# Attention encoder in fp32 on one core: scores and one transpose stand earlier in the per-head order, and the gate's multiply moves from GpSimd to VectorE

## The chip, the cores and the metric

The program runs on 1 core of one Trainium2 chip. A core has a matrix engine (TensorE, PE in the profile, with its weight loads as PEld), a vector engine (VectorE, DVE), an engine for functions (ScalarE, ACT), GpSimd (POOL) and a queue engine that issues transfers (SyncE, SP). Each engine runs its own instructions in the order in which they are written; engines wait for each other by semaphores. The metric is the device time of one execution in microseconds (us).

## The reference, cut to what matters

Two requests of 512 tokens and 1024 features go through two layers and a last norm. The change touches only the first layer, the dilated attention with 8 heads of 128 features:

```python
proj = h @ w_in                       # per group g (3 of them): q, k, v; and one gate
s = q @ k.T * scale + alibi + mask    # groups with dilation 1, 4 and 16
lse = logsumexp(s);  p = exp(s - lse);  o = p @ v
wts = softmax over the three groups of lse
o = sum over the groups of wts * o
y = o * silu(gate)
return y @ w_out
```

Everything is fp32. The kernel splits each fp32 operand of a matmul into a high part and a low part and adds three products (`SPLIT_PRODUCT`).

## The kernel before, in words

`stage_a` does the first layer, one head after the other; heads 1 to 6 are a loop, head 0 and head 7 are written out. `stage_b_in` and `stage_b_heads` do the second layer and are not touched.

**Pairs and products.** A head has ten blocks of weights (three q, three k, three v, one gate), taken as five pairs (`PAIRS`; pair 0 is q0 and k0, pair 1 is q1 and k1, pair 2 is q2 and k2, pair 3 is v2 and the gate, pair 4 is v0 and v1). A pair is a product of a 2x2 by a 2x2 matrix of blocks, done with seven products by Winograd's scheme. They run on PE in the order p1, p6, p2, p7, p5, p4, p3, each with 12 matmuls of 128x512 (L1080). Each product has its own weight: the raw quarters a11, a12, a22 and the sums s1 to s4. So a head is 35 products.

**What stands around a product.** VectorE makes the sums of weights of the next pair (`mix`, L806), splits off the low part of a11, s2 and a12 (`split` of VectorE, L787), and adds up the products' results out of PSUM (`combine`, L841: u2, u3, c22, c21, c12). ScalarE makes the high parts (L622, and L672 for q and k). GpSimd makes the low parts of the other weights (L530) and of q and k (`take`, L546, three for a pair: c22, c21, c12), and multiplies the gate (L557). SyncE fetches the next pair's quarters (L448).

**The attention of the head** runs between the products. `score` on PE multiplies q by k: in kind s0 (six matmuls, L1165) and in s1 and s2 (eight, L1171 and L1173). Score 0 of a kind waits for the low part of c21, that is for the second `take` of its pair, which has to follow c21 on VectorE and the high part on ScalarE. The values and the probabilities are transposed on PE (`turn`, L1091), and each of them is taken by ScalarE (L699) and then by VectorE (L939).

**The gate.** `gating` on VectorE turns exp(-gate) into 1/(1+exp(-gate)): an addition (L854) and a reciprocal (L855); GpSimd then multiplies by the gate (L557). It is done for the two requests, `gate1` then `gate0`, in pair 4.

**The order.** All of it is written out by hand. `beside(r)` says for pair r which steps of the attention come behind each product, and `pair_steps` which steps of the pair itself: each engine goes through the same list and does the steps that are its own. `last_pair` adds to the last pair of head 7 the fetches and the splits of the output weights and of the stored heads (`fetch`, `group`; ScalarE L695, then GpSimd L535 for groups 1, 3, 5, 7, 6 and VectorE L944 for 0, 2, 4), and `TAIL` is the order behind it: the probabilities of head 7 turned and weighed beside the output product (`part`, L1194).

What a step waits for on PE:

```python
if p == "p6": pe.wait_ge(combined, combined_no(h, r - 1, "c21") + 1)   # and for w_split["s2"]
elif p == "p7": pe.wait_ge(combined, combined_no(h, r, "u2") + 1)
...
elif s[1:] == (2, 1):                                                  # the turn of v2, request 1
    src = part2
    pe.wait_ge(combined, combined_no(h, 3, "c12") + 1)
...
pe.wait_ge(qk_lo, low_no(h, r, "c12" if b else "c21") + 1)             # a score
```

The split of s2 on VectorE waits in turn for the sum s4, since s4 is made from s2.

Of the kernel before, what the change touches and what calls it, by code (L numbers as in the profile page):

```python
# [12 lines left out]
ALU = mybir.AluOpType  # L13
# [80 lines left out]
def beside(r):  # L94
# [15 lines left out]
            "p3": []},  # L110
        2: {"p1": [("score", "s1", 0), ("score", "s1", 1)],
# [13 lines left out]
        4: {"p1": [("gate", 1), ("weights", 0)],  # L125
            "p6": [("gate", 0), ("v_turn", 2, 1), ("weights", 1)],
# [9 lines left out]
def pair_steps(r, order):  # L136
    w, extra = r + 1, beside(r)
# [9 lines left out]
        "p3": [("sum", r, "c12"), ("mix", w, "s4"), ("lo", w, "s2"), ("lo", w, "a12"), ("take", r, "c12")],  # L147
# [39 lines left out]
def last_pair():  # L187
    after = {"p1": [("fetch", 0)], "p6": [("fetch", 1)], "p2": [("fetch", 2), ("fetch", 7)],
             "p7": [("fetch", 3), ("group", 0)], "p5": [("fetch", 4), ("group", 1)],
             "p4": [("fetch", 5), ("group", 2)], "p3": []}  # L190
    out = []
    for s in pair_steps(NPAIR - 1, PRODUCTS):
# [12 lines left out]
TAIL = [("late",), ("turn", 0, 0), ("turn", 0, 1), ("fetch", 6), ("part", 0, 0), ("part", 1, 0), ("group", 3),  # L205
        ("weigh", 0, 0), ("turn", 0, 2), ("part", 2, 0), ("group", 4), ("weigh", 0, 1), ("turn", 0, 3), ("part", 3, 0), ("weigh", 0, 2), ("turn", 1, 0),
        ("part", 4, 0), ("weigh", 0, 3), ("gated", 0), ("own", 0), ("turn", 1, 1), ("group", 5), ("part", 0, 1), ("part", 1, 1),
# [81 lines left out]
def stage_a(nc, io, X, after, ident, minus_half, x_loaded, x_at):  # L289


    with ExitStack() as ctx:
# [96 lines left out]
        chained = sem("chained")  # L389
# [116 lines left out]
        def _(pool):  # L506
# [41 lines left out]
            def body(h, steps):  # L548
                for s in steps:
                    if s[0] == "lo" and s[2] not in BY_VECTOR:  # L550
                        split(h, s[1], s[2])
                    elif s[0] == "take" and s[1] < 3:
                        take(h, s[1], s[2])
                    elif s[0] == "gate":
                        e, g = gate_e[:, s[1], :], gate[:, s[1], :]
                        pool.wait_ge(chained, h * len(CHAIN) + CHAIN.index(f"gate{s[1]}b") + 1)
                        pool.tensor_tensor(g, g, e, ALU.mult).then_inc(gate_ready, 1)  # L557
                    elif s[0] == "group" and s[1] in GROUPS_BY[0]:
                        split_group(s[1])
# [201 lines left out]
        def _(dve):  # L761
# [1687 lines left out]
```

## Time and profile before

| | |
|---|---|
| median of 3 runs | 1736.49 us (1735.51 to 1737.28) |
| the profiled execution | 1735.51 us |
| its span, first to last instruction | 1733.7 us |
| PE busy | 1635.9 us (94%) |
| VectorE busy | 1288.4 us (74%) |
| ScalarE busy | 860.6 us (50%) |
| GpSimd busy | 744.8 us (43%) |
| mean granted TensorE clock | 0.985 |

The profiled execution is the fastest of the three; 1.8 us of it lie outside the span. A busy PE is one on which a matmul is in flight; matmuls overlap, so a matmul that "took" 0.39 us is followed by the next after 0.23 us. All times within the trace are counted from the start of the span. Head 3, which the rows below show, is an ordinary pass of the loop.

### The profile page before, as it was taken

To read this page: it belongs to the slowest core of one execution; us is meant where nothing else is said; L and a number is where in the kernel's file an instruction comes from. 1 tells how busy PE (TensorE), PEld (TensorE's weight loads), DVE (VectorE), ACT (ScalarE), POOL (GpSimd) and SP (SyncE) were. 2 spreads that over 40 slices of the span, in tenths; PEclk is the share of its full clock that TensorE was granted. 3 is DMA by queue.
4 is the path that set the end of the run, shared out by engine and by line. 5 is a ranking of instruction groups with operands and counts; after the bars stand their busy time and mean duration, and the time that the engine had idled before them with its cause. 6 is when DMAs were issued, how large, how long until landed. Compare 5 with 4: busy or idle time off the path is not lost. (4 is left out here: it accounts for less than half of the span.)

```text
span 1733.7 us, 26134 instructions
## 1 busy us (share of the span) xinstructions
PE 1635.9 (94%) x8288; PEld 1370.1 (79%) x8288; DVE 1288.4 (74%) x2177; ACT 860.6 (50%) x1791; POOL 744.8 (43%) x571
## 2 busy tenths in 40 slices
PE   3899999999999999999999989999998999999995
PEld 2787887877878878878878778789886888888884
DVE  4678687687786796785876861143997988888998
ACT  4445444444353453453454452132317877777775
POOL 5443343332332433423423332021217777777772
PEclk8999999999999999999999999989999999999998
DMA  4111111111111111111111161021101000000002
GB/s 151 42 52 43 56 62 49 42 60 43 60 43 48 54 60 53 41 57 54 60 49 38 53 226 49 11 84 37 55 0 32 18 27 27 27 27 27 4 9 115
DMA packets 39720, 88.76 MB, mean 51 GB/s; under 512 B 4592, under 2 KB 4720, under 8 KB 39408
## 3 DMA queue, kind: packets, MB, share of 16 engines
q1 hardware_dynamic: 39664, 88.04, 14.9%
q8 instruction: 32, 0.52, 0.1%
q14 instruction: 24, 0.20, 0.0%
HBM read 80.16 MB, written 7.86 MB: 51 GB/s over the span
## 5 line engine op out<-in xcount | busy, mean ns | idle before, releaser
L1080 PE MATMUL bankA<-hT_t,w_high 128*128 128x512 f32 x1280 | 405.7, 398 | 20.4 <-DVE w_low L787 12.9
L530 POOL TENSOR_TENSOR w_low<-w_low_raw,w_high 128x512 fp32r<-128x512 f32 x120 | 168.6, 1420 | 421.7 <-ACT w_high L622 421.7
L1080 PE MATMUL bankA<-hT_b,w_high 128*128 128x512 f32 x960 | 304.9, 399 | 14.2 <-DVE w_low L787 7.2
L1080 PEld LDWEIGHTS bankA<-hT_t,w_high 128*128 128x128 f32 x1280 | 233.1, 189 | 71.4 <-issue 15.5
L1080 PE MATMUL bankA<-hT_t,w_low 128*128 128x512 f32 x640 | 250.5, 391 | 0.0
L1080 PEld LDWEIGHTS bankA<-hT_b,w_high 128*128 128x128 f32 x960 | 175.9, 190 | 47.6 <-DVE w_low L787 12.5
L841 DVE TENSOR_TENSOR part<-bankA,part 128x512 f32<-128x512 f32 x176 | 120.3, 684 | 107.9 <-PE bankA L1080 107.7
L622 ACT ACTIVATE w_high<-w_low_raw 128x512 fp32r<-128x512 f32 x240 | 143.1, 622 | 94.4 <-PE bankA L1080 59.5
L1080 PE MATMUL bankA<-hT_b,w_low 128*128 128x512 f32 x480 | 188.6, 393 | 0.0
L546 POOL TENSOR_TENSOR qk<-part,qk 128x512 fp32r<-128x512 f32 x72 | 105.9, 1470 | 143.3 <-ACT qk L672 143.3
L787 DVE TENSOR_TENSOR w_low<-w_low_raw,w_high 128x512 fp32r<-128x512 f32 x120 | 137.0, 1168 | 8.6 <-POOL w_low_raw L524 4.4
L1080 PEld LDWEIGHTS bankA<-hT_t,w_low 128*128 128x128 f32 x640 | 120.6, 188 | 26.6
L1950 POOL TENSOR_TENSOR probb<-probb,inv 128x512 f32<-128x512 f32 x96 | 100.6, 1048 | 41.2 <-DVE inv L2132 35.1
L939 DVE TENSOR_TENSOR store<-bankA,store 128x512 fp32r<-128x512 f32 x112 | 76.0, 683 | 56.8 <-ACT store L699 56.0
L1080 PEld LDWEIGHTS bankA<-hT_b,w_low 128*128 128x128 f32 x480 | 91.0, 190 | 20.0
L672 ACT ACTIVATE qk<-part 128x512 fp32r<-128x512 f32 x72 | 45.5, 632 | 118.0 <-DVE part L841 118.0
L699 ACT ACTIVATE store<-bankA 128x512 fp32r<-128x512 f32 x112 | 65.6, 591 | 63.7 <-PE bankA L1091 63.2
L2136 DVE TENSOR_TENSOR pTbl<-bankB,pTbh 128x512 fp32r<-128x512 f32 x128 | 86.7, 685 | 13.2 <-ACT pTbh L2050 11.6
L806 DVE TENSOR_TENSOR w_low_raw<-w_low_raw 128x512 f32<-128x512 f32 x117 | 89.8, 767 | 6.4 <-issue 5.0
L680 ACT ACTIVATE X<-X,negmax 128x256 f32<-128x256 f32 x128 | 63.5, 497 | 61.8 <-DVE negmax L909 61.6
L2039 ACT ACTIVATE probb<-bankB,negmaxb 128x512 f32<-128x512 f32 x128 | 87.6, 688 | 8.2 <-DVE negmaxb L2121 7.0
L2050 ACT ACTIVATE pTbh<-bankB 128x512 fp32r<-128x512 f32 x128 | 75.3, 596 | 28.8 <-PE bankB L2249 28.0
(258 smaller groups left out, 3823.1 us busy)
## 6 DMA issues: line engine op xcount, KB each, us to landing
w_low_raw<-a_w_in SPq DMA_DIRECT2D x120, 256.0 KB, 2.9
w_late<-a_w_in SPq DMA_DIRECT2D x40, 256.0 KB, 2.6
X<-x_prompt SPq DMA_DIRECT2D x8, 512.0 KB, 7.7
X<-x_sample SPq DMA_DIRECT2D x8, 512.0 KB, 7.7
bias<-alibi SPq DMA_DIRECT2D x8, 512.0 KB, 3.9
gateT<-b_w_gate SPq DMA_DIRECT2D x8, 512.0 KB, 4.0
raw_o<-b_w_out SPq DMA_DIRECT2D x16, 256.0 KB, 2.7
y_heads<-gate SPq DMA_DIRECT2D x14, 256.0 KB, 2.1
```

Source lines behind the costliest of these rows:

```text
L530: pool.tensor_tensor(weight(LO, w), raw(w), weight(HI, w), ALU.subtract).then_inc(w_split[w], 1)
L546: pool.tensor_tensor(lo, src, hi, ALU.subtract).then_inc(qk_lo, 1)
L622: act.activation(weight(HI, w), raw(w), ACT.Copy).then_inc(w_hi[w], 1)
L787: dve.tensor_tensor(weight(LO, w), raw(w), weight(HI, w), ALU.subtract).then_inc(w_split[w], 1)
L806: dve.tensor_tensor(raw(w), raw(one), raw(two), op).then_inc(mixed, 1)
L841: dve.tensor_tensor(dst, ps, add, ALU.add).then_inc(combined, 1)
L939: dve.tensor_tensor(dst, turn_ps[turn_slot(s)][:, :], hi, ALU.subtract).then_inc(turn_taken, 1)
L1080: ins = pe.matmul(ps[:, :], weight(a, w)[:, k * P:(k + 1) * P], tokens(c, o, k), start=(fresh and i == 0), stop=(i == last), skip_group_ch ...
L1950: pool.tensor_tensor(tile, tile, inv[:, u, t:t + 1].to_broadcast([P, S]), ALU.mult).then_inc(prob_ready, 1)
L2039: act.activation(prob[:, u % 2, t, :], ps[:, :], ACT.Exp, bias=negmax[:, u, t:t + 1], accum_out=total[:, u, t:t + 1]).then_inc(ring_taken[ ...
L2050: act.activation(pT[HI][:, kb % 2, :], turn_ps[turning(p, s)[1]][:, :], ACT.Copy).then_inc(turn_hi, 1)
L2136: dve.tensor_tensor(pT[LO][:, kb % 2, :], turn_ps[turning(p, s)[1]][:, :], pT[HI][:, kb % 2, :], ALU.subtract).then_inc(turn_taken, 1)
```

## The change

1. **The scores 0 and 1 of s1 and of s2** stood behind p1 of the following pair. They now stand behind p3 of their own pair, ahead of that p1. The maximum over the first request of the dilated scores (`("max", 1, 0)`) goes with s2, and its exponential (`("exp", 1, 0)`) moves from p6 to p1 of pair 3.
2. **The turn of v2 for request 1** (`("v_turn", 2, 1)`) stood behind p6 of pair 4, and on VectorE behind both gates. It now stands behind p1 and ahead of both.
3. **In every p3** the combination c12 stood ahead of the sum s4 and of the low part of s2. It now stands behind these two.
4. **The gate's multiply** moves from GpSimd to VectorE, right behind each reciprocal.
5. **At the end of head 7** the splits of groups 3 and 4 move from `TAIL` to the end of the last pair, ahead of the late turn and the first turns of probabilities; group 5 moves a little forward.

```diff
-            "p3": []},
-        2: {"p1": [("score", "s1", 0), ("score", "s1", 1)],
+            "p3": [("score", "s1", 0), ("score", "s1", 1)]},
+        2: {"p1": [],
...
-        3: {"p1": [("score", "s2", 0), ("score", "s2", 1), ("max", 1, 0)],
-            "p6": [("score", "s2", 2), ("score", "s2", 3), ("exp", 1, 0), ("max", 1, 1)],
+            "p3": [("score", "s2", 0), ("score", "s2", 1), ("max", 1, 0)]},
+        3: {"p1": [("exp", 1, 0)],
+            "p6": [("score", "s2", 2), ("score", "s2", 3), ("max", 1, 1)],
...
-        4: {"p1": [("gate", 1), ("weights", 0)],
-            "p6": [("gate", 0), ("v_turn", 2, 1), ("weights", 1)],
+        4: {"p1": [("v_turn", 2, 1), ("gate", 1), ("weights", 0)],
+            "p6": [("gate", 0), ("weights", 1)],
...
-        "p3": [("sum", r, "c12"), ("mix", w, "s4"), ("lo", w, "s2"), ("lo", w, "a12"), ("take", r, "c12")],
+        "p3": [("mix", w, "s4"), ("lo", w, "s2"), ("sum", r, "c12"), ("lo", w, "a12"), ("take", r, "c12")],
...
-             "p4": [("fetch", 5), ("group", 2)], "p3": []}
+             "p4": [("fetch", 5), ("group", 2)], "p3": [("group", 3), ("group", 4)]}
...
-                    elif s[0] == "gate":
-                        e, g = gate_e[:, s[1], :], gate[:, s[1], :]
-                        pool.wait_ge(chained, h * len(CHAIN) + CHAIN.index(f"gate{s[1]}b") + 1)
-                        pool.tensor_tensor(g, g, e, ALU.mult).then_inc(gate_ready, 1)
...
             def gating(h, b):
-                e = gate_e[:, b, :]
+                e, g = gate_e[:, b, :], gate[:, b, :]
                 dve.wait_ge(gate_exp, h * 2 + 2 - b)
                 chain(dve.tensor_scalar(e, e, 1.0, None, ALU.add), h, f"gate{b}a")
-                dve.reciprocal(e, e).then_inc(chained, 1)
+                chain(dve.reciprocal(e, e), h, f"gate{b}b")
+                dve.tensor_tensor(g, g, e, ALU.mult).then_inc(gate_ready, 1)
```

**PE, from pair 1 to pair 2 of a loop head.** `hT_b_84` are the tokens of p3, `hT_b_78` those of p1; the rows with `qk` are the score. Before:

```order
L1080 MATMUL bankA<-hT_b_84,w_low 128x512
L1080 MATMUL bankA<-hT_b_78,w_high 128x512 x2
L1080 MATMUL bankA<-hT_b_78,w_low 128x512
L1080 MATMUL bankA<-hT_b_78,w_high 128x512 x2
L1080 MATMUL bankA<-hT_b_78,w_low 128x512
L1080 MATMUL bankA<-hT_b_78,w_high 128x512 x2
L1080 MATMUL bankA<-hT_b_78,w_low 128x512
L1080 MATMUL bankA<-hT_b_78,w_high 128x512 x2
L1080 MATMUL bankA<-hT_b_78,w_low 128x512
L1171 MATMUL bankA<-qk 128x256
L1173 MATMUL bankA<-qk 128x128
```

And now (the lines of the new file are 3 lower here):

```order
L1077 MATMUL bankA<-hT_b_84,w_low 128x512
L1168 MATMUL bankA<-qk 128x256
L1170 MATMUL bankA<-qk 128x128
L1168 MATMUL bankA<-qk 128x256
L1170 MATMUL bankA<-qk 128x128
L1168 MATMUL bankA<-qk 128x256
L1170 MATMUL bankA<-qk 128x128
L1168 MATMUL bankA<-qk 128x256
L1170 MATMUL bankA<-qk 128x128
L1077 MATMUL bankA<-hT_b_78,w_high 128x512 x2
```

The first score of s1 has moved from behind the whole of p1 to right behind p3; pair 2 to pair 3 reads the same.

**PE, around p1 and p6 of pair 4 of a loop head.** `hT_t_79` are the tokens of p6, `hT_b_80` those of p2, and `part` is the buffer of c12, so the row with `ident,part` is the turn of v2. Before:

```order
L1080 MATMUL bankA<-hT_b_78,w_low 128x512
L1063 REGISTER_ALU
L1080 MATMUL bankA<-hT_t_79,w_high 128x512 x2
L1080 MATMUL bankA<-hT_t_79,w_low 128x512
L1080 MATMUL bankA<-hT_t_79,w_high 128x512 x2
L1080 MATMUL bankA<-hT_t_79,w_low 128x512
L1080 MATMUL bankA<-hT_t_79,w_high 128x512 x2
L1080 MATMUL bankA<-hT_t_79,w_low 128x512
L1080 MATMUL bankA<-hT_t_79,w_high 128x512 x2
L1080 MATMUL bankA<-hT_t_79,w_low 128x512
L1104 REGISTER_ALU
L1091 MATMUL bankA<-ident,part 128x128 x4
```

And now:

```order
L1077 MATMUL bankA<-hT_b_78,w_low 128x512
L1101 REGISTER_ALU
L1088 MATMUL bankA<-ident,part 128x128 x4
L1060 REGISTER_ALU
L1077 MATMUL bankA<-hT_t_79,w_high 128x512 x2
```

The turn, which waits for c12, now stands between p1 and p6.

**VectorE, from pair 3 to pair 4** (of head 0, where no register rows stand between; the loop has the same order). `wt_blk` is the last step of the joint softmax, `bankA,part` a combination, `w_low_raw<-w_low_raw` a sum of weights, `store<-bankA,store` the take of a turn. Before:

```order
L934 COPY wt_blk<-wt 32x2 x16
L841 TENSOR_TENSOR part<-bankA,part 128x512
L806 TENSOR_TENSOR w_low_raw<-w_low_raw 128x512
L787 TENSOR_TENSOR w_low<-w_low_raw,w_high 128x512 x2
L854 TENSOR_SCALAR store_raw<-store_raw 128x512
L855 RECIPROCAL store_raw<-store_raw 128x512
L841 TENSOR_TENSOR part<-bankA,part 128x512
L854 TENSOR_SCALAR store_raw<-store_raw 128x512
L855 RECIPROCAL store_raw<-store_raw 128x512
L939 TENSOR_TENSOR store<-bankA,store 128x512
L841 TENSOR_TENSOR part<-bankA,part 128x512
```

And now:

```order
L931 COPY wt_blk<-wt 32x2 x16
L802 TENSOR_TENSOR w_low_raw<-w_low_raw 128x512
L783 TENSOR_TENSOR w_low<-w_low_raw,w_high 128x512
L837 TENSOR_TENSOR part<-bankA,part 128x512
L783 TENSOR_TENSOR w_low<-w_low_raw,w_high 128x512
L936 TENSOR_TENSOR store<-bankA,store 128x512
L850 TENSOR_SCALAR store_raw<-store_raw 128x512
L851 RECIPROCAL store_raw<-store_raw 128x512
L852 TENSOR_TENSOR gate<-gate,store_raw 128x512
L837 TENSOR_TENSOR part<-bankA,part 128x512
L850 TENSOR_SCALAR store_raw<-store_raw 128x512
L851 RECIPROCAL store_raw<-store_raw 128x512
```

c12 (the first combination) stands behind s4 and s2; the take of the turn and a multiply stand ahead of u2 (the second combination), and a second multiply stands behind the second reciprocal.

## Rows read from the trace of the kernel before

**Rows 1.** The page, part 5: the costliest group; busy, mean ns, idle before it.

```profile
L1080 PE MATMUL bankA<-hT_t,w_high 128*128 128x512 f32 x1280 | 405.7, 398 | 20.4 <-DVE w_low L787 12.9
```

**Rows 2.** Timeline, PE, first p1 matmuls of pair 2 (head 3): start, length, count, [idle before].

```profile
462.03 0.39 PE L1080 MATMUL bankA<-hT_b,w_low 128*128 128x512 f32 x1
462.26 0.62 PE L1080 MATMUL bankA<-hT_b,w_high 128*128 128x512 f32 x2
```

**Rows 3.** Timeline, PE, head 3: the first matmuls of p6 and of p7, pair 4.

```profile
509.42 0.73 PE L1080 MATMUL bankA<-hT_t,w_high 128*128 128x512 f32 x2 [1.57 <-DVE w_low L787]
...
516.41 0.72 PE L1080 MATMUL bankA<-hT_t,w_high 128*128 128x512 f32 x2 [0.77 <-DVE part L841]
```

**Rows 4.** Timeline, VectorE, head 3, u3 of pair 3, and from c12 of pair 3 into pair 4.

```profile
496.52 0.69 DVE L841 TENSOR_TENSOR part<-bankA,part 128x512 f32<-128x512 f32 x1 [1.64 <-PE bankA L1080]
...
507.27 0.69 DVE L841 TENSOR_TENSOR part<-bankA,part 128x512 f32<-128x512 f32 x1
507.88 0.68 DVE L806 TENSOR_TENSOR w_low_raw<-w_low_raw 128x512 f32<-128x512 f32 x1
508.60 2.38 DVE L787 TENSOR_TENSOR w_low<-w_low_raw,w_high 128x512 fp32r<-128x512 f32 x2
510.90 1.52 DVE L854 TENSOR_SCALAR store_raw<-store_raw 128x512 f32<-128x512 f32 x1
512.46 3.35 DVE L855 RECIPROCAL store_raw<-store_raw 128x512 f32<-128x512 f32 x1
515.73 0.63 DVE L841 TENSOR_TENSOR part<-bankA,part 128x512 f32<-128x512 f32 x1
516.27 1.18 DVE L854 TENSOR_SCALAR store_raw<-store_raw 128x512 f32<-128x512 f32 x1
```

**Rows 5.** Timeline, GpSimd, pair 4 of head 3.

```profile
509.08 3.06 POOL L530 TENSOR_TENSOR w_low<-w_low_raw,w_high 128x512 fp32r<-128x512 f32 x2 [10.12 <-ACT w_high L622]
515.89 1.28 POOL L557 TENSOR_TENSOR gate<-gate,store_raw 128x512 f32<-128x512 f32 x1 [3.75 <-DVE store_raw L855]
```

**Rows 6.** Timeline, VectorE and GpSimd, pair 1 of head 3: a11, c21 and c21's low part.

```profile
459.17 1.67 DVE L787 TENSOR_TENSOR w_low<-w_low_raw,w_high 128x512 fp32r<-128x512 f32 x1
460.76 0.68 DVE L841 TENSOR_TENSOR part<-bankA,part 128x512 f32<-128x512 f32 x1
...
462.18 1.30 POOL L546 TENSOR_TENSOR qk<-part,qk 128x512 fp32r<-128x512 f32 x1 [1.89 <-ACT qk L672]
```

**Rows 7.** Timeline, head 0, pair 0, whose score stands behind p3 already.

```profile
72.72 1.27 POOL L546 TENSOR_TENSOR qk<-part,qk 128x512 fp32r<-128x512 f32 x1 [5.56 <-ACT qk L672]
...
74.14 0.95 PE L1165 MATMUL bankA<-qk 128*128 128x256 f32 x6 [1.42 <-POOL qk L546]
```

**Rows 8.** Timeline: that place in head 0, pair 1, and in head 7, pair 2.

```profile
96.04 1.30 POOL L546 TENSOR_TENSOR qk<-part,qk 128x512 fp32r<-128x512 f32 x1 [1.89 <-ACT qk L672]
...
96.21 0.62 PE L1080 MATMUL bankA<-hT_b,w_high 128*128 128x512 f32 x2
...
970.22 1.30 POOL L546 TENSOR_TENSOR qk<-part,qk 128x512 fp32r<-128x512 f32 x1 [1.89 <-ACT qk L672]
...
970.39 0.39 PE L1080 MATMUL bankA<-hT_b,w_high 128*128 128x512 f32 x1
```

**Rows 9.** Timeline, PE, tail: the turn of probabilities 1, and the first weighing.

```profile
1021.97 1.11 PE L1091 MATMUL bankA<-ident,X 128*128 128x128 f32 x4 [0.75 <-DVE store L939]
...
1026.55 0.64 PE L1137 MATMUL bankA<-store 128*128 128x256 f32 x4
```

**Rows 10.** Timeline, GpSimd and VectorE, tail: the low parts of groups 3 and 4.

```profile
1025.17 3.49 POOL L535 TENSOR_TENSOR hT_t<-hT_raw_t,hT_t 128x1536 fp32r<-128x1536 f32 x1 [8.13 <-ACT hT_t L695]
...
1030.33 2.29 DVE L944 TENSOR_TENSOR hT_t<-hT_raw_t,hT_t 128x2048 fp32r<-128x2048 f32 x1 [1.11 <-ACT hT_t L695]
```

**Rows 11.** Timeline, then windows (engines busy, granted clock, DMA): head 0, p6, pair 4.

```profile
143.41 0.73 PE L1080 MATMUL bankA<-hT_t,w_high 128*128 128x512 f32 x2 [1.90 <-DVE w_low L787]
...
143.40:147.60 4.20, 4.19 (x11) 3.31 (x12) 4.17 (x3) 2.45 (x7) 2.80 (x2) 0.59 0.05 20
```

More of the change, by code:

```diff
@@ L116, in beside @@
             "p4": [],
-            "p3": []},
-        3: {"p1": [("score", "s2", 0), ("score", "s2", 1), ("max", 1, 0)],
-            "p6": [("score", "s2", 2), ("score", "s2", 3), ("exp", 1, 0), ("max", 1, 1)],
+            "p3": [("score", "s2", 0), ("score", "s2", 1), ("max", 1, 0)]},
+        3: {"p1": [("exp", 1, 0)],
+            "p6": [("score", "s2", 2), ("score", "s2", 3), ("max", 1, 1)],
             "p2": [("exp", 1, 1)],
@@ L204 @@
 FIVE = range(5)
-TAIL = [("late",), ("turn", 0, 0), ("turn", 0, 1), ("fetch", 6), ("part", 0, 0), ("part", 1, 0), ("group", 3),
-        ("weigh", 0, 0), ("turn", 0, 2), ("part", 2, 0), ("group", 4), ("weigh", 0, 1), ("turn", 0, 3), ("part", 3, 0), ("weigh", 0, 2), ("turn", 1, 0),
-        ("part", 4, 0), ("weigh", 0, 3), ("gated", 0), ("own", 0), ("turn", 1, 1), ("group", 5), ("part", 0, 1), ("part", 1, 1),
+TAIL = [("late",), ("turn", 0, 0), ("turn", 0, 1), ("fetch", 6), ("part", 0, 0), ("part", 1, 0), ("weigh", 0, 0), ("turn", 0, 2),
+        ("part", 2, 0), ("group", 5), ("weigh", 0, 1), ("turn", 0, 3), ("part", 3, 0), ("weigh", 0, 2), ("turn", 1, 0),
+        ("part", 4, 0), ("weigh", 0, 3), ("gated", 0), ("own", 0), ("turn", 1, 1), ("part", 0, 1), ("part", 1, 1),
         ("weigh", 1, 0), ("turn", 1, 2), ("part", 2, 1), ("weigh", 1, 1), ("turn", 1, 3), ("part", 3, 1), ("group", 7),
```

## The prediction

> **What bounds the kernel now.** I read the page first: PE is busy for 94% of the span, and its costliest group, the products, has 20.4 us of idle time before it in 1280 matmuls [rows 1]. So the kernel goes at PE's pace, and an edit is worth what it takes from, or adds to, the few places where PE stands still. Next I read the timeline of one ordinary head, the loop's head 3, for those places. Matmuls of one product start 0.23 us apart (two in a row take 0.62 us, one alone 0.39), so a product's 12 take 2.7 us; and from the last of p3 to the first of p1 it is the same 0.23: there PE does not wait [rows 2]. The two waits in a head of the kind that the change could end are in pair 4: 1.57 us before p6, for the low part of s2, and 0.77 us before p7, for u2, both from VectorE [rows 3]. VectorE's own rows there stand without an idle gap [rows 4]: from c12 on it is what PE waits for. Last I read GpSimd beside it, whose splits share that time [rows 5], and whose low part of c21 a score waits for [rows 6].
>
> **The change part by part.** The sum is made on the profiled execution, 1735.5 us, of which 1733.7 are the span; it is 1.0 us under the median of 1736.5.
>
> *The turn of v2 ahead of p6, and c12 behind s2 (parts 2 and 3).* These two meet. Today VectorE does c12 at 507.27, s4 at 507.88 (0.61 later), the low part of s2 at 508.60 (0.72 later), done at about 508.60 + 0.69 = 509.29, and p6 starts at 509.42 [rows 3, 4]. Now s4 starts at 507.27, s2 at 507.99, c12 at 508.60, done at 509.29. The low part of s2 is thus 0.61 us earlier, but PE meets the turn first, and the turn needs c12: it starts at 509.42, exactly where p6 did. p6 follows the turn, p2 follows p6, and p2 starts where it did, since the turn stood between p6 and p2 before. Worth: 0. The time that part 3 takes from the wait, part 2 makes PE spend waiting for c12. At the other pairs, c12 is 0.61 + 0.72 = 1.3 us later; its takes are needed only by the scores 2 and 3 behind the next p6, two products later, so that is hidden.
>
> *The multiply on VectorE (part 4), and the take of the turn ahead of the gates.* The take (0.61 us from start to start, as its neighbours) would delay the addition of the first gate. But that addition took 1.52 us and ended at 512.42, and GpSimd's two splits ended at 509.08 + 3.06 = 512.14, 0.28 us earlier; the second addition took 1.18 us and ended at 517.45, again 0.28 us behind the end of GpSimd's multiply (517.17) [rows 4, 5]. So VectorE mostly waited inside these rows, and I put the take into that waiting time: the reciprocal still starts at 512.46 and ends at 515.81. Were the 1.52 us the addition's own instead, the take would add 0.6 us a head, some 4 us in all. The Trainium skill's page "SBUF — State Buffer", section "Who interferes with whom", says that a VectorE instruction that wants the port pair it shares with GpSimd blocks until GpSimd's instruction is over; by it the take costs nothing, and the trace agrees, with the same 0.28 us at both places. Behind the reciprocal the multiply is new and ahead of u2: 0.04 us until it starts, as between addition and reciprocal, 0.08 us of overlap that is lost, and 0.61 us to the next start. u2 comes at 515.73 + 0.73 = 516.46, and p7, which started 0.05 us behind u2's end, starts 0.73 us later. In exchange the second addition has no GpSimd multiply beside it and ends some 0.9 us sooner by its own length, and the second multiply takes 0.7 of that; u3 behind it is late by 0.7 + 0.7 - 0.9 = 0.5 us at most. Nobody waits: p4 needs it behind p5, which itself is 0.73 us late. So 0.73 us in each of heads 1 to 6: 4.4 us. In head 0, p7 was not waiting, and I count 0.1. In head 7 the delay ends in a wait for c22 behind p4 that group 0's split on VectorE sets: 0. From below, the multiply costs nothing if u2 could go ahead; from above 1.3 us a head more, if GpSimd's third split, freed of the multiply ahead of it, got in before the addition (a split is 1.28 to 1.5 us). I take 0.73: GpSimd's second split started only after VectorE's waiting one had gone through (two take 3.06 us where a lone multiply takes 1.28), so the one that waits gets its turn.
>
> *The scores behind p3 (part 1).* This is the large term. A score 0 needs the low part of c21. In pair 1 of head 3, VectorE adds c21 up at 460.76, ScalarE makes the high part, and GpSimd the low part from 462.18 to 463.48 [rows 6]; p3 is through and p1 starts at 462.26 [rows 2]. Today PE has p1 to do in that time and does not wait. Now the score is next. The only score that already stands behind p3 without cover is that of head 0, pair 0: GpSimd ended at 73.99 and the score started at 74.14, 0.15 us later, after 1.42 us of idle [rows 7]. So in head 3 it starts at 463.63, 1.37 us after p1 would have. Nothing on that chain is touched ahead of c21: the order up to p4 is the same. All sixteen places (pairs 1 and 2 of eight heads) look alike: in the first, head 0, GpSimd ends 1.13 us behind p1's start, in the last, head 7, 1.13 us [rows 8], in heads 1 to 6 1.22 us as here. So 12 times 1.37 and 4 times 1.28 us: 16.4 + 5.1 = 21.5 us. What could pay it back? VectorE gets ahead of PE by as much, but the wait before p6 of pair 4 is set by what VectorE does after p7 of pair 3, and it had been idle for 1.64 us before that u3 [rows 4], so a lead is lost there. The maximum and the exponential come earlier too, and nobody waits for them. Bounds: 0, if c21's low part were ready, and 16 times 1.42, the one wait of this kind that the trace has, 22.7 us.
>
> *The tail (part 5).* ScalarE now has the high parts of groups 3 and 4 ahead of the late turn, and VectorE has group 4's low part (2.29 us) ahead of the late turn's take, for which the turn of probabilities 1 waits on PE at 1021.97 [rows 9, 10]. GpSimd starts group 3's (3.49 us) about 2 us before VectorE gets there, and blocks it for the rest. The ends are 2.3 us (VectorE's alone) and 5.8 us (both one after the other); my estimate is 3.7 us. Twelve output matmuls and a turn follow until the first weighing, 4.6 us today at a partly lowered clock, 3.1 us at 0.23 us each. So the weighing comes 2.3 to 3.7 us later: 3.0. No PE wait on groups 3 to 5 exists today that their moving could end.
>
> Sum: 21.5 + 4.4 + 0.1 + 3.0 = 29.0 us; 1735.5 + 29.0 = 1764.5 us. About 0.2% (3.5 us) is what a measurement of this kernel can tell from no change.
>
> **The rivals.**
>
> *A: the lead is paid back.* If VectorE is not held at u3 of pair 3, the 2.7 us that PE loses to the scores per head shorten the wait before p6 by up to its 1.57 us [rows 3]: 8 x 1.57 = 12.6, and 1752 us. For it: VectorE is the bound there. Against it: the chain starts at a product that is late by as much.
>
> *B: more waiting in pair 4.* Either GpSimd's third split goes ahead of the first addition (1.3 us in 7 heads, 9 us), or the clock falls. In head 0, PE stood idle for 1.90 us before p6 of pair 4 and the granted clock fell: over that p6 it was 0.59 of full [rows 11], and p6 took 4.2 us where 2.7 is usual, 1.5 us more. In head 3, after 1.57 us, it did not fall. Now a wait of the same 1.6 us is followed by one of about 1.5 before p7 instead of 0.77. One fall a head in 7 heads is 10 us. Either gives 1774 us.
>
> *C: not slower.* The low half of c21 comes before p3 ends. The place is VectorE's split of a11, which takes 1.67 us where a sum of two such operands takes 0.68 [rows 4], by my reading because GpSimd's take of c22 runs beside it [rows 6]. Without that, c21 is 1.0 us earlier and the score waits 0.4; if it were earlier by 1.37 us or more, the 21.5 us vanish, and the same lead at c12 lets PE do the turn in its waiting time, 0.5 us in each of 8 heads, and the multiply is covered: 1735.5 - 4 + 1 = 1732 us. It decides at 1.37 us. Against it: the change touches neither GpSimd's take of c22 nor anything ahead of c21.
>
> **How the numbers follow.** The forecast has 0.70, with its own range of 1759 to 1769; A 0.10 (1752); B 0.15 (1774); C 0.05 (1732). Predicted is the likeliest, 1764.5 us. The range reaches down to A and up to most of B: 1751 to 1774. Faster by over 0.2% has 0.03 and the same 0.03 (both in C and in mishaps between it and A); slower has 0.94.
>
> **What would show it.** In the trace after, score 0 of s1 and s2 shows an idle gap of 1.2 to 1.4 us before it, released by GpSimd's take, sixteen times, and p1 behind it none. The turn of v2 starts where p6 did, after 1.6 us for c12. p7 of pair 4 waits about 1.5 us for u2, and the first addition still ends with a GpSimd split while the second takes 0.3 to 0.7 us. A loop head takes 2 x 1.37 + 0.73 = 3.5 us more from p1 to p1. In the tail the turn of probabilities 1 comes over 3 us behind the one before it. The forecast is wrong if the scores do not wait, if the wait before p6 or the turn shrinks below 1.2 us, or if the granted clock shows falls inside the loop.

## The result: slower by 1.5%, where it was forecast

The changed kernel takes 1763.52 us, the median of 4 runs (1762.26 to 1763.94), beside 1736.37 us for the kernel before (1735.51 to 1737.28, 4 runs). The ratio is 1.0155 with an interval of 1.0138 to 1.0173. The forecast was 1764.5 us. The profiled execution of it took 1764.53 us, and its span grew by 29.0 us, from 1733.7 to 1762.7.

That the total fits to a microsecond is partly luck. Four terms were off by 1.5 to 1.7 us each: the scores and pair 4 cost less than forecast, the tail cost more, and 1.6 us in head 0 and outside the heads were not forecast at all. One step of the prediction is refuted below. The 29.0 us compare the fastest execution of the kernel before with the slowest of the changed one; between the medians there are 27.15 us.

The page of the kernel after, the group of the products [rows 1]:

```profile
L1077 PE MATMUL bankA<-hT_t,w_high 128*128 128x512 f32 x1280 | 403.4, 396 | 14.8 <-DVE part L837 12.8
```

The idle time before this group even fell, from 20.4 to 14.8 us: the turn of v2 has taken over p6's wait, and the scores have a group of their own. What PE waits for, by line, shows where it went. The view of waits of the kernel after, PE: engine, line and releaser, then us in total, times, longest:

```profile
PE bankA L1168 <- POOL qk L546: 17.3, 16, 1.1
...
PE bankA L1077 <- DVE part L837: 12.8, 8, 1.7
PE bankA L1088 <- DVE part L837: 12.4, 8, 1.9
PE bankA L1088 <- DVE store L936: 11.4, 8, 3.7
```

In order: the sixteen scores behind p3; p7 of pair 4, which waits for u2; the turn of v2, which waits for c12 where p6 had waited; and the turns of probabilities, of which the longest, 3.7 us, is the one in the tail.

**The scores.** Timeline of the kernel after, GpSimd and PE, head 3, pair 1 (start, length, count, idle before), which answers to [rows 2, 6]:

```profile
471.43 1.26 POOL L546 TENSOR_TENSOR qk<-part,qk 128x512 fp32r<-128x512 f32 x1 [1.89 <-ACT qk L668]
...
471.28 0.39 PE L1077 MATMUL bankA<-hT_b,w_low 128*128 128x512 f32 x1
472.75 0.39 PE L1168 MATMUL bankA<-qk 128*128 128x256 f32 x1 [1.08 <-POOL qk L546]
```

GpSimd ends at 472.69 and the score starts 0.06 us later. Without a wait it would have come 0.23 us behind the last matmul of p3, at 471.51; it comes at 472.75, so PE loses 1.24 us there. It loses 1.24 or 1.25 us at each of the sixteen places.

**Pair 4.** Timeline of the kernel after, PE, then VectorE and GpSimd, head 3 [rows 3 to 5]:

```profile
521.00 0.66 PE L1088 MATMUL bankA<-ident,part 128*128 128x128 f32 x4 [1.50 <-DVE part L837]
...
528.76 0.73 PE L1077 MATMUL bankA<-hT_t,w_high 128*128 128x512 f32 x2 [1.62 <-DVE part L837]
...
520.25 0.68 DVE L837 TENSOR_TENSOR part<-bankA,part 128x512 f32<-128x512 f32 x1
520.86 1.70 DVE L783 TENSOR_TENSOR w_low<-w_low_raw,w_high 128x512 fp32r<-128x512 f32 x1
522.48 0.68 DVE L936 TENSOR_TENSOR store<-bankA,store 128x512 fp32r<-128x512 f32 x1
523.08 0.92 DVE L850 TENSOR_SCALAR store_raw<-store_raw 128x512 f32<-128x512 f32 x1
527.41 0.69 DVE L852 TENSOR_TENSOR gate<-gate,store_raw 128x512 f32<-128x512 f32 x1
528.03 0.68 DVE L837 TENSOR_TENSOR part<-bankA,part 128x512 f32<-128x512 f32 x1
528.63 0.42 DVE L850 TENSOR_SCALAR store_raw<-store_raw 128x512 f32<-128x512 f32 x1
...
520.73 2.98 POOL L530 TENSOR_TENSOR w_low<-w_low_raw,w_high 128x512 fp32r<-128x512 f32 x2 [10.12 <-ACT w_high L618]
523.66 1.49 POOL L530 TENSOR_TENSOR w_low<-w_late,w_high 128x512 fp32r<-128x512 f32 x1
```

The take of the turn (522.48) pushed the addition from 1.52 us of length down to 0.92: it still ends 0.29 us behind GpSimd's second split (520.73 + 2.98 = 523.71; 523.08 + 0.92 = 524.00). The second addition, with GpSimd idle, takes 0.42. So the take was free, as forecast, and GpSimd's third split did not get in front. The multiply (527.41) is the one thing that is new ahead of u2.

**The tail.** Timeline of the kernel after, PE, VectorE and GpSimd, around the turn of probabilities 1 [rows 9, 10]. The first row is the late turn:

```profile
1043.62 0.73 PE L1088 MATMUL bankA<-ident,vT 128*128 128x128 f32 x4 [2.84 <-DVE vT L835]
1049.12 1.12 PE L1088 MATMUL bankA<-ident,X 128*128 128x128 f32 x4 [3.72 <-DVE store L936]
...
1044.62 3.84 DVE L941 TENSOR_TENSOR hT_t<-hT_raw_t,hT_t 128x2048 fp32r<-128x2048 f32 x1 [0.46 <-ACT hT_t L691]
1048.38 1.28 DVE L936 TENSOR_TENSOR store<-bankA,store 128x512 fp32r<-128x512 f32 x2
...
1042.86 3.45 POOL L535 TENSOR_TENSOR hT_t<-hT_raw_t,hT_t 128x1536 fp32r<-128x1536 f32 x1 [2.12 <-ACT hT_t L691]
```

Group 4's low part takes 3.84 us on VectorE where it took 2.29 [rows 10], and GpSimd's split of group 3 ends inside it, at 1046.31. The take of the late turn then comes at 1048.38, and PE has stood for 3.72 us.

**The account.** For the rest of the text a product's time is counted from its first matmul to that of the next product, and the time of a loop head from p1 to p1. Each is a difference of starts read from the timeline of PE.

| | before | after | difference | forecast |
|---|---|---|---|---|
| heads 1 to 6, scores: p3 of one pair, p1 and p6 of the next, 12 places | 2.72 + 3.69 + 3.73 | 4.93 + 2.82 + 3.60 | 12 x 1.21 = 14.5 | 16.4 |
| the same in heads 0 and 7, 4 places | 10.00 | 11.32 | 4 x 1.32 = 5.3 | 5.1 |
| heads 1 to 6, pair 4: p1, p6, p2, p7 and p4 (p5 did not change) | 17.93 | 18.45 | 6 x 0.52 = 3.1 | 4.4 |
| heads 0 and 7, pair 4, p1 to p4 | | | -0.2 | 0.1 |
| tail, from p3 of the last pair to the first weighing | | | 4.5 | 3.0 |
| pair 0 of head 0, and what lies ahead of and behind all this | | | 1.6 | 0 |

The lines add up to 28.8 of the 29.0 us. A loop head went from 121.85 to 124.83 us, 2.98 more; 3.47 were forecast.

### The profile page after: what moved, and what is told of

The parts are those of the page before. It is cut to its first block and busy times, and to the rows that moved or that the text cites. A ratio compares the mean times of both kernels' runs of the same rounds, so it can differ in the third digit from the quotient of the medians.

```text
span 1762.7 us, 26134 instructions
## 1 busy us (share of the span) xinstructions
PE 1640.5 (93%) x8288; PEld 1371.9 (78%) x8288; DVE 1265.9 (72%) x2193; ACT 858.1 (49%) x1791; POOL 722.9 (41%) x555
## 5 line engine op out<-in xcount | busy, mean ns | idle before, releaser
L1077 PE MATMUL bankA<-hT_t,w_high 128*128 128x512 f32 x1280 | 403.4, 396 | 14.8 <-DVE part L837 12.8
L546 POOL TENSOR_TENSOR qk<-part,qk 128x512 fp32r<-128x512 f32 x72 | 101.9, 1415 | 189.7 <-ACT qk L668 189.7
L802 DVE TENSOR_TENSOR w_low_raw<-w_low_raw 128x512 f32<-128x512 f32 x117 | 98.4, 841 | 33.8 <-PE bankA L1077 32.2
L783 DVE TENSOR_TENSOR w_low<-w_low_raw,w_high 128x512 fp32r<-128x512 f32 x120 | 113.5, 946 | 8.4 <-POOL w_low_raw L524 4.1
L1077 PEld LDWEIGHTS bankA<-hT_b,w_low 128*128 128x128 f32 x480 | 91.2, 190 | 20.4
L2118 DVE TENSOR_REDUCE negmaxb<-bankB 128x1 f32<-128x512 f32 x128 | 86.3, 680 | 2.4 <-PE bankB L2235 2.1
```

Source lines behind the costliest of these rows:

```text
L546: pool.tensor_tensor(lo, src, hi, ALU.subtract).then_inc(qk_lo, 1)
L783: dve.tensor_tensor(weight(LO, w), raw(w), weight(HI, w), ALU.subtract).then_inc(w_split[w], 1)
L802: dve.tensor_tensor(raw(w), raw(one), raw(two), op).then_inc(mixed, 1)
L1077: ins = pe.matmul(ps[:, :], weight(a, w)[:, k * P:(k + 1) * P], tokens(c, o, k), start=(fresh and i == 0), stop=(i == last), skip_group_ch ...
L2118: dve.tensor_reduce(negmax[:, u, t:t + 1], ps[:, :], AX.X, ALU.max, negate=True).then_inc(negmax_ready, 1)
```

## The experiments

Each ratio is against runs of the kernel before on the same chip. The first eight take parts alone, and undo or shift one; the last four look for a version that beats both kernels.

**Part 1 alone: the scores.** The edit is part 1 of the change, on the kernel before:

```diff
-            "p3": []},
-        2: {"p1": [("score", "s1", 0), ("score", "s1", 1)],
+            "p3": [("score", "s1", 0), ("score", "s1", 1)]},
+        2: {"p1": [],
...
-        3: {"p1": [("score", "s2", 0), ("score", "s2", 1), ("max", 1, 0)],
+        3: {"p1": [("exp", 1, 0)],
```

> The kernel before with part 1 alone (scores 0 and 1 behind p3). Theory: the scores wait for c21's low part, 1.24 us in each of the sixteen places as in the trace of after, and nothing is paid back: 1736.4 + 20 = 1756 us, a loop head 2.4 us longer, the wait before p6 of pair 4 still 1.57 us. Rival (the lead is paid back at p6): the wait before p6 shrinks below 1 us and the kernel takes 1745 to 1750 us.

Measured: 1756.37 us beside 1736.84, ratio 1.0114 (1.0097 to 1.0131), so 19.5 us. A loop head takes 124.32 us, 2.47 more. Pair 4 did not move: p1 takes 4.46 and p2 3.79, as before. Rival A, by which the wait before p6 of pair 4 would give the time back, is out. Waits of PE in this kernel, from 300 to 880 us of the span, then the same of the kernel before:

```profile
PE bankA L1171 <- POOL qk L546: 10.8, 10, 1.1
PE bankA L1080 <- DVE w_low L787: 6.3, 4, 1.6
```

```profile
PE bankA L1080 <- DVE w_low L787: 7.8, 5, 1.6
```

The scores' wait is new, and the wait of 1.6 us for the low part of s2 stands at 1.6 us a time as it did (the stretch holds pair 4 of four heads of this kernel and of five of the other).

**The change without part 1.** The scores stand where they stood, the rest is changed:

```diff
-        2: {"p1": [],
+        2: {"p1": [("score", "s1", 0), ("score", "s1", 1)],
```

> The changed kernel with part 1 undone, parts 2 to 5 left in. Theory: 1763.5 - 20 = 1743.5 us, a loop head 122.4 us (121.85 of before and 0.5 for the multiply). Rival (the parts need each other, the scores' wait only shows where c12 stands late): 1750 us or more.

Measured: 1742.16 us, ratio 1.0030 (1.0019 to 1.0042), and 122.12 us a loop head. That is 5.3 us above the kernel before, so 21.8 of the change's 27.15 us go with part 1 when it is taken out of the whole, and 19.5 come with it when it is put in alone.

**Part 4 alone: the multiply on VectorE.**

```diff
-                dve.reciprocal(e, e).then_inc(chained, 1)
+                chain(dve.reciprocal(e, e), h, f"gate{b}b")
+                dve.tensor_tensor(g, g, e, ALU.mult).then_inc(gate_ready, 1)
```

> The kernel before with part 4 alone (the gate's multiply on VectorE). Theory: u2 of pair 4 and with it p7 0.73 us later, part of it given back behind p4: 0.5 to 0.7 us a loop head, 1736.4 + 4 = 1740.5 us; p6 starts where it did. Rival (the lock matters more: without the multiply beside it the second addition is 0.9 us shorter and VectorE is ahead at c22): 1736 us or less.

Measured: 1741.03 us, ratio 1.0026 (1.0015 to 1.0037). A loop head takes 122.50 us, 0.65 more: p2, which ends in the wait for u2, went from 3.79 to 4.58, and p4 gives 0.19 back (3.27 to 3.08). The waits of PE in this kernel, 300 to 880 us:

```profile
PE bankA L1077 <- DVE part L837: 6.2, 4, 1.6
```

Beside 0.8 us a time in the kernel before, p7 now waits for twice as long, by about the multiply.

**Part 5 alone: groups 3 and 4 earlier.**

```diff
-             "p4": [("fetch", 5), ("group", 2)], "p3": []}
+             "p4": [("fetch", 5), ("group", 2)], "p3": [("group", 3), ("group", 4)]}
```

> The kernel before with part 5 alone (groups 3 and 4 split ahead of the late turn). Theory: the turn of probabilities 1 waits for the late turn's take behind group 4's split, 3.4 us later than before, and the matmuls behind it run at the half clock: 1736.4 + 4.5 = 1741 us, loop heads unchanged at 121.8 us. Rival (the tail's 4.5 us came from the other parts' delays): 1737 us.

Measured: 1740.78 us, ratio 1.0023 (1.0014 to 1.0033), 3.9 us; loop heads 121.87 as before. The waits of PE over the whole span:

```profile
PE bankA L1091 <- DVE store L939: 10.1, 9, 3.6
```

The longest of these, 3.6 us, was 1.1 in the kernel before. The cost is in the tail; no loop head has it.

**Parts 2 and 3 together: the turn ahead of p6, c12 behind s2.** The edit is parts 2 and 3 as the change has them.

> The kernel before with parts 2 and 3 together (turn of v2 ahead of p6, c12 behind s2). Theory: they cancel at p6, and p7 waits for u2 anyway: a loop head 121.8 us as before, 1736.4 us within 1. Rival (one of the two is worth something alone and the other costs it): this run cannot tell, the next two do.

Measured: 1733.66 us beside 1736.67, ratio 0.9986 (0.9977 to 0.9996), 121.44 us a loop head, 0.41 less. In pair 4 nothing is gained to speak of: p1, p6 and p2 take 4.79 + 2.83 + 3.75 = 11.37 us where they took 11.44. The gain lies elsewhere, and the next two runs say whose it is.

**Part 2 alone: the turn ahead of p6.**

```diff
-        4: {"p1": [("gate", 1), ("weights", 0)],
-            "p6": [("gate", 0), ("v_turn", 2, 1), ("weights", 1)],
+        4: {"p1": [("v_turn", 2, 1), ("gate", 1), ("weights", 0)],
+            "p6": [("gate", 0), ("weights", 1)],
```

> The kernel before with part 2 alone. Theory U2: p7 of pair 4 waits for u2, which VectorE's chain sets (s4, two splits, addition, reciprocal, u2), so the turn done in the waiting time before p6 only lengthens the wait before p7: a loop head 121.8 us, 1736.4 us. Rival P6 (the wait before p6 is worth what it shows): 0.48 us less a head, 1733 us.

Measured: 1735.49 us, ratio 0.9996 (0.9986 to 1.0005), 121.87 us a loop head: no change. Timeline of this kernel, PE, head 3, pair 4:

```profile
507.19 0.66 PE L1091 MATMUL bankA<-ident,part 128*128 128x128 f32 x4 [0.18 <-DVE part L841]
508.59 0.73 PE L1080 MATMUL bankA<-hT_t,w_high 128*128 128x512 f32 x2 [0.74 <-DVE w_low L787]
...
515.58 0.74 PE L1080 MATMUL bankA<-hT_t,w_high 128*128 128x512 f32 x2 [1.25 <-DVE part L841]
```

The turn runs inside the time in which PE waited, 0.18 us late. p6 still waits for s2 behind it; and the 0.3 us by which p2 starts earlier reappear in front of p7, which waits 1.25 us where it waited 0.77 [rows 3]. u2 comes when VectorE's row of gate, reciprocal and u2 is through, whatever PE does.

**Part 3 alone: c12 behind s4 and the low part of s2.**

```diff
-        "p3": [("sum", r, "c12"), ("mix", w, "s4"), ("lo", w, "s2"), ("lo", w, "a12"), ("take", r, "c12")],
+        "p3": [("mix", w, "s4"), ("lo", w, "s2"), ("sum", r, "c12"), ("lo", w, "a12"), ("take", r, "c12")],
```

> The kernel before with part 3 alone: p6 of pair 4 starts 0.6 us sooner. Theory U2: p7 waits for u2 as before, a loop head 121.8 us, 1736.4 us. Rival P6: 0.6 us less a head, 1732 us.

Measured: 1733.87 us, ratio 0.9985 (0.9976 to 0.9995), 121.48 us a loop head, 0.37 less. In pair 4 the wait before p6 shrinks (p1 4.45 to 3.85) and p7's grows (p2 3.79 to some 4.3): 0.6 us won and 0.5 lost again. The larger part of the gain is in pairs 2 and 3, where p1 and p6 took 3.69 + 3.73 and take 3.60 + 3.68: 0.14 us each, 0.28 of the head's 0.37. Heads 0 and 7 take 3.60 + 3.68 there in the kernel before already, so this gain exists in the six loop heads only. VectorE and GpSimd show why. Timeline, head 3, from pair 1 to pair 2, first this kernel, then the kernel before:

```profile
462.70 0.69 DVE L787 TENSOR_TENSOR w_low<-w_low_raw,w_high 128x512 fp32r<-128x512 f32 x1
...
463.91 0.68 DVE L787 TENSOR_TENSOR w_low<-w_low_raw,w_high 128x512 fp32r<-128x512 f32 x1
...
464.74 1.30 POOL L546 TENSOR_TENSOR qk<-part,qk 128x512 fp32r<-128x512 f32 x1 [2.62 <-ACT qk L672]
```

```profile
464.06 2.37 DVE L787 TENSOR_TENSOR w_low<-w_low_raw,w_high 128x512 fp32r<-128x512 f32 x2
...
463.99 1.30 POOL L546 TENSOR_TENSOR qk<-part,qk 128x512 fp32r<-128x512 f32 x1 [0.51 <-ACT qk L672]
```

In the kernel before, the split of s2 starts 0.07 us behind GpSimd's take of c12, and two splits take 2.37 us together. With c12 behind s2, GpSimd cannot have c12 yet: each split takes 0.69. The split of s2 starts no sooner for it, 1.80 us behind the first matmul of p1 in both kernels (462.70 - 460.90 here, 464.06 - 462.26 before), because the sum s4 ahead of it now runs beside GpSimd and takes 1.57 us; the gain here is the shorter split alone. By the Trainium skill's page "SBUF — State Buffer", section "Who interferes with whom", a VectorE instruction with two inputs in SBUF contends with one of GpSimd that reads SBUF; the trace agrees, with the same operation at 0.68 us alone and about 1.7 beside GpSimd.

**The change with a11's low part behind c21.** This is rival C's place: VectorE's split of a11 stands ahead of c21 and takes 1.67 us beside GpSimd [rows 6]; behind c21 it takes 0.68 (second row below).

```diff
-               ("hi", w, "s1"), ("hi", w, "s2"), ("lo", w, "a11")],
-        "p4": [("sum", r, "c21"), ("take", r, "c21"), ("hi", w, "a22")],
+               ("hi", w, "s1"), ("hi", w, "s2")],
+        "p4": [("sum", r, "c21"), ("take", r, "c21"), ("lo", w, "a11"), ("hi", w, "a22")],
```

> The changed kernel, and in each pair VectorE makes the low part of a11 behind c21 instead of ahead of it (p4 instead of p5). Theory (the score waits for the chain c21, high part, low part): c21 0.96 us sooner, the wait before score 0 some 0.3 us instead of 1.24, 16 x 0.95 = 15 us less than after, 1748 us. Rival (GpSimd, not VectorE, sets c21's low part, or the score waits for something else): the wait stays above 1 us and the kernel at 1762 us.

Measured: 1749.61 us, ratio 1.0076 (1.0060 to 1.0093), 13.9 us less than the change. A loop head takes 122.65 us. Timeline of this kernel, VectorE, GpSimd and PE, head 3, pair 1, and the window of a fall of the clock in head 5 (us, then busy time of PE, PEld, DVE, ACT and POOL, granted clock, DMA):

```profile
461.53 0.69 DVE L837 TENSOR_TENSOR part<-bankA,part 128x512 f32<-128x512 f32 x1 [0.61 <-PE bankA L1077]
462.14 0.68 DVE L783 TENSOR_TENSOR w_low<-w_low_raw,w_high 128x512 fp32r<-128x512 f32 x1
...
462.97 1.30 POOL L546 TENSOR_TENSOR qk<-part,qk 128x512 fp32r<-128x512 f32 x1 [0.88 <-ACT qk L668]
...
463.83 0.39 PE L1077 MATMUL bankA<-hT_b,w_low 128*128 128x512 f32 x1
464.32 0.39 PE L1168 MATMUL bankA<-qk 128*128 128x256 f32 x1
...
764.90:768.30 3.40, 3.40 (x9) 2.63 (x10) 3.37 (x2) 0.62 (x2) 0.00 (x0) 0.51 0.09 33
```

VectorE now waits for PE in front of c21, so c21 is as early as it can be, and the score follows 0.26 us behind where it would be without a wait (463.83 + 0.23 = 464.06) instead of 1.24. In heads 0 and 7 the wait is 0.36 us. The chain c21, high part, low part, score sets it, by its own length of 2.74 us from c21's start to GpSimd's end (461.53 to 464.27), which is more than the 2.72 us that the product p3 takes, and c21 cannot start before p4 is through. As long as the chain keeps this length, an earlier c21 shortens the wait and cannot end it. The window shows what rival B spoke of: behind a wait of 1.85 us before p7 of pair 4, in one of the six loop heads, the granted clock is 0.51, the level of 1.2 GHz, and the p7 there takes 4.80 us instead of 3.22. In the other five the same wait of 1.85 to 1.89 us has no such fall behind it. In the profiled execution of the change no loop head has this.

**Gates later.** Part 3, the first gate behind p6 and the second behind p7, each behind its combination on VectorE; the multiply stays on GpSimd.

```diff
-        4: {"p1": [("gate", 1), ("weights", 0)],
-            "p6": [("gate", 0), ("v_turn", 2, 1), ("weights", 1)],
+        4: {"p1": [("weights", 0)],
+            "p6": [("gate", 1), ("v_turn", 2, 1), ("weights", 1)],
...
-            "p7": [("v_turn", 0, 0)],
+            "p7": [("gate", 0), ("v_turn", 0, 0)],
```

> A version of the kernel before for speed: c12 behind s2 (part 3) and both gates one step later, gate 1 behind u2 in p6, gate 0 behind u3 in p7; the multiply stays on GpSimd. Theory U2 (the pair-4 wait is VectorE's chain to u2, of which addition and reciprocal are 5 us): u2 is free at the end of p6, the wait before p7 goes, p7 about 1.6 us sooner, a loop head 119.8 to 120.5 us, 1736.6 - 3 - 10 = 1724 us. Rival (VectorE has no room: it only moves the wait to c22, c12 and the next head): 121 to 122 us a head, 1731 us or more.

Measured: 1732.07 us beside 1737.07, ratio 0.9973 (0.9963 to 0.9982), 121.47 us a loop head. The wait before p7 is gone, and one of the same size stands behind p4: beside part 3 alone, p2 went from 4.31 to 2.86 us, p4 from 3.28 to 4.79, and a loop head takes what it took there (121.48). Timeline of this kernel, PE and VectorE, head 3:

```profile
524.47 0.65 PE L1091 MATMUL bankA<-ident,part 128*128 128x128 f32 x4 [1.50 <-DVE part L841]
...
511.57 0.69 DVE L841 TENSOR_TENSOR part<-bankA,part 128x512 f32<-128x512 f32 x1 [1.40 <-PE bankA L1091]
512.18 0.68 DVE L854 TENSOR_SCALAR store_raw<-store_raw 128x512 f32<-128x512 f32 x1
...
518.28 1.52 DVE L854 TENSOR_SCALAR store_raw<-store_raw 128x512 f32<-128x512 f32 x1
```

VectorE has the same work before the head's end, and PE meets it at the next thing it needs. With the gates later, VectorE itself now stands idle for 1.40 us in front of u2 (the second row), time in which it used to work on a gate. The large gain that I had hoped for did not come; the rival, that the wait only moves, holds.

**The second gate behind p2 instead.**

```diff
-            "p2": [],
+            "p2": [("gate", 0)],
```

> As the version before, but gate 0 in p2, ahead of u3. Theory: u3 comes behind the second reciprocal, some 2.5 us later than it could, p4 just misses it or just gets it; c22 is not delayed: 1724 to 1727 us. Rival as above: 1731 us or more.

Measured: 1736.89 us, ratio 0.9998 (0.9989 to 1.0008). p5 takes 4.64 us instead of 2.86: the wait stands before p4, larger than in the run before.

**Less work on VectorE: the addition 1 + exp on ScalarE.** On top of the gates later:

```diff
-                    act.activation(gate_e[:, b, :], gate[:, b, :], ACT.Exp, scale=-1.0).then_inc(gate_exp, 1)
+                    e = gate_e[:, b, :]
+                    act.activation(e, gate[:, b, :], ACT.Exp, scale=-1.0).then_inc(gate_exp, 1)
+                    act.wait_ge(gate_exp, h * 2 + 2 - b)
+                    act.activation(e, e, ACT.Copy, bias=1.0).then_inc(gate_one, 1)
...
-                chain(dve.tensor_scalar(e, e, 1.0, None, ALU.add), h, f"gate{b}a")
```

> As the version with both gates later, and the addition of the gates on ScalarE, behind its exponential, in place of VectorE. There the wait had moved to the turn behind p4 (1.66 us, for c22 behind the second reciprocal). Theory (VectorE's chain is what is short): 0.68 + 1.52 us of additions leave VectorE ahead of c22, the turn waits 0.2 us, a loop head 120.0 us, 1732.1 - 11 = 1721 us. Rival (ScalarE's two more instructions delay the high parts that p6 or p1 need): 1730 us or more.

Measured: 1722.24 us beside 1737.18, ratio 0.9916 (0.9899 to 0.9932); a loop head takes 119.88 us, 1.97 less than before. This version beats both kernels. Timeline of VectorE, head 3, then the waits of PE from 300 to 880 us:

```profile
497.82 2.76 DVE L937 COPY wt_blk<-wt 32x2 f32<-32x2 f32 x16
...
511.16 0.69 DVE L845 TENSOR_TENSOR part<-bankA,part 128x512 f32<-128x512 f32 x1 [1.01 <-PE bankA L1083]
```

```profile
PE bankA L1083 <- DVE w_low L791: 4.9, 5, 1.0
PE bankA L1094 <- DVE store L942: 3.5, 4, 0.9
```

The first row is the scatter, which the next run moves. VectorE is idle for 1.01 us before u3 where it was idle for 0.29 in the run with both gates later: it has caught up with PE, and the wait of 1.50 us behind p4 has no successor. The two additions that left VectorE took 0.68 and 1.52 us there.

**The scatter later.** On top of that, the scatter of the joint softmax goes behind p4 of pair 3, to the start of pair 4, and the second step of the weights behind p7.

```diff
-            "p4": [("scatter",)],
+            "p4": [],
...
-        4: {"p1": [("weights", 0)],
+        4: {"p1": [("scatter",), ("weights", 0)],
```

> The version before, and the scatter of the softmax weights (2.76 us on VectorE) behind the splits at the start of pair 4, the second weighing of probabilities behind p7. Theory: the wait of 1.14 us before p6 goes too, a loop head 118.9 us, 1721 - 8 = 1713 us. Rival (the saved time comes back at c11, c12 or the first turns of the next head): 1719 to 1722 us, with the turns of the next head waiting longer than 1.2 us.

Measured: 1725.70 us, ratio 0.9931 (0.9915 to 0.9948), 3.5 us more than the run before. The waits of PE, 300 to 880 us, then the timeline of VectorE and GpSimd, head 3:

```profile
PE bankA L1094 <- ACT vT L662: 3.4, 5, 0.7
...
PE bankA L1083 <- DVE part L845: 3.0, 5, 0.6
...
502.92 5.91 DVE L937 COPY wt_blk<-wt 32x2 f32<-32x2 f32 x16
504.29 2.55 POOL L531 TENSOR_TENSOR w_low<-w_low_raw,w_high 128x512 fp32r<-128x512 f32 x2 [10.12 <-ACT w_high L623]
```

The wait before p6 is gone, and two others of 0.7 and 0.6 us stand there instead. VectorE now goes through the scatter's 16 small copies at the start of pair 4, ahead of u2 and of ScalarE's weighing, and there GpSimd's splits run beside them: the copies take 5.91 us together, where they took 2.76 in their old place. Three of the sixteen hold the difference. Each takes about 1.2 us and ends with one of GpSimd's splits, where a copy takes 0.16 us otherwise. So this run does not show what a later scatter is worth where GpSimd is idle.

## Why the prediction came out as it did

**The scores: the mechanism right, the size close.** The wait is where it was said to be, sixteen times, released by GpSimd's take of c21. The wait itself is 1.24 us and not 1.37: in the loop the score starts 0.05 to 0.06 us behind GpSimd's end, and the 0.15 that I took from head 0 holds in heads 0 and 7 alone; GpSimd's end comes 1.18 us behind the place of p1, not 1.22. Beyond the wait I missed that PE's delay also covers a small wait for the low part of s2 in the p1 and p6 behind it, the 0.14 us that part 3 alone takes away as well. A place cost 1.21 us in the loop and 1.32 in heads 0 and 7, which have that small wait in neither kernel. It was not visible as an idle gap worth a row, and I had written that only two waits of a head could end.

**Parts 2 and 3: "Worth: 0" failed for the two by themselves.** For pair 4 it holds: p1 and p6 take 7.65 us before and after. But part 3 alone made the kernel 2.8 us faster. My step "at the other pairs, c12 is 1.3 us later" asked only who is late behind the edit. It did not ask what the low part of s2 gains, namely that it no longer runs beside GpSimd's take of c12. I had that very slowdown in my hand for a11 and did not look for it at s2. In the change itself the gain does not add up with the rest, since part 1 ends the same small wait before p6: with part 1 alone, p1 and p6 take what they take in the change (2.82 and 3.60 us). So the 0 fits the change, but not for the reason that the prediction gave.

**The gain of part 2** is zero for another reason than I gave when it stands alone. PE waits for VectorE at p7 again, so whatever PE gains ahead of p7 is lost there. The prediction's account, by which the turn fills the wait only as far as c12 lets it, was right for the two together.

**The multiply: right in size, with a return that I left out.** p2 got longer by 0.71 us in the change and 0.79 alone, 0.73 was forecast. But the turn behind p4 was itself waiting, for 0.19 us that a late p5 covers: 0.52 is left.

**The tail: right in place, too small.** The wait of 3.7 us was in the estimate, and the 3.0 is the middle between 3.7 and the 2.3 that would be left if the matmuls behind it ran at the full clock. They ran slower than before instead. Windows from the turn of probabilities 1 to the first weighing, first of the kernel after (with the wait ahead of it), then of the kernel before (us, busy time of PE, PEld, DVE, ACT, POOL, granted clock, DMA):

```profile
1045.20:1049.10 3.90, 0.20 (x1) 0.00 (x0) 3.90 (x3) 0.60 (x1) 1.11 (x1) 0.50 1.02 416
1049.10:1054.80 5.70, 5.68 (x17) 4.64 (x18) 1.25 (x2) 0.60 (x1) 0.00 (x0) 0.54 0.19 75
```

```profile
1021.97:1026.55 4.58, 4.58 (x17) 3.85 (x18) 1.36 (x2) 1.97 (x2) 1.38 (x1) 0.69 1.01 391
```

The same 17 instructions take 5.64 us at a granted clock of 0.54 instead of 4.58 at 0.69: 1.1 us. The wait was 3.72 us instead of 0.75. The clock had fallen before this wait and not by it: it is 0.50 all through the wait, and it fell at 1044 us, behind the 2.84 us for which PE waits ahead of the late turn. The kernel before waits 2.81 us there and has a fall behind it too, but of 3.4 us in place of 10.2. All four profiled kernels with part 5 have the 10.2 us, and none of the others has more than 6.8. I had taken the lowered clock of before for something that would only get better.

**What was not in the sum.** In pair 0 of head 0, p7 takes 6.14 us instead of 4.53, with no edit near it. The windows of this p7, kernel after and kernel before, show the clock at work:

```profile
52.70:58.84 6.14, 6.13 (x28) 5.04 (x29) 1.61 (x3) 1.79 (x3) 1.25 (x2) 0.72 0.43 131
```

```profile
53.54:58.07 4.53, 4.52 (x28) 3.83 (x29) 1.60 (x3) 1.80 (x3) 0.95 (x1) 1.00 0.45 146
```

The same 28 instructions run at a granted clock of 0.72 instead of 1.00, behind the same idle time of 2.06 us of PE. Six of the fourteen profiles have this fall, among them that of part 5 alone, which touches nothing ahead of head 7; so it is not the change's. It goes the other way in pair 4 of head 0: there the clock was low over p6 in the kernel before (4.80 us) and is not in the change (2.82), which paid for the longer p1 and p2 around it. With part 1, 4 or 5 alone the wait of 1.90 us ahead of this p6 is as it was, and the clock did not fall (3.21 to 3.23 us). That these two falls nearly cancel in the total is luck. From p1 to p1, head 0 took 138.5 to 143.0 us in the profiles of the other kernels, 140.6 before and 144.5 in the change.

**The whole.** Alone, the parts cost 19.5 + 4.2 + 3.9 - 2.8 - 1.2 (parts 2 and 3 as 1733.87 and 1735.49 beside 1736.67) = 23.6 us, or 24.6 with parts 2 and 3 as measured together (-3.0). The change costs 27.15. Of the 2.5 us between, the gain of part 3 that part 1 had already taken (0.28 us in each of the six loop heads, 1.7) is the piece that the product times show; the rest is within what such medians can tell.

Of the rivals, A is refuted by the scores alone. B's first half, GpSimd's third split ahead of the addition, did not occur; its second half, the clock, occurred once in six loop heads in the run with the early c21 and not in the loop of the profile of the change. C would have needed an earlier c21, and the run that made it earlier still waits 0.26 us at each such score of the loop.

## What to carry to other kernels

Where a consumer is moved right behind its producer, the wait is the length of the chain between them less the work that stood there; read it from the timeline and multiply by the places. When two instructions on one engine change places, ask for both of them what runs beside them on the engine that shares their port, and not only who is waiting. The scatter's copies, 2.76 us in one place and 5.91 in another, are the same lesson. And a wait that PE has on a busy engine may only move when steps change places: the reorderings of the gates tried here moved it, and taking two additions (0.68 and 1.52 us) off VectorE ended it.

## What the runs showed of the hardware

- Of two engines that want the same path, the one that waits gets its turn at the instruction boundary: GpSimd's two splits in a row take 2.98 and 3.06 us with VectorE beside them, and the third did not get ahead of VectorE's waiting addition, which ended 0.28 and 0.29 us behind a GpSimd end in both kernels.
- VectorE's copies of 32x2 elements take 0.16 us each. Beside GpSimd's splits, in the run with the scatter later, three of them take 1.16 to 1.24 us, and each of the three ends 0.02 to 0.03 us behind a split.
- A score starts 0.05 to 0.06 us behind the end of GpSimd's instruction in the loop, and 0.15 us in heads 0 and 7, which are written out.
- The same idle time of PE is followed by a lowered clock in one execution and not in another: 1.90 us before p6 in head 0 in the kernel before, but not with part 1, 4 or 5 alone; 1.85 us before p7 in one of six loop heads with the early c21. In the loop of the change, with waits of 1.50 to 1.65 us, the clock never fell. In the tail every profile has one fall: for 3.4 us in eight of the ten without part 5 and for 6.8 in the other two, and for 10.2 us in the four with part 5, where a wait of 3.6 to 3.7 us stands inside the stretch.
